# Splitting late tokens and branches on ScalarE and VectorE, and rounding slabs in the attentions' last steps

## The diff under test

The late tokens are split in four pieces of two tiles: ScalarE makes the high parts during the memory projection, VectorE the low parts in the last four of its top-k steps. Their buffers move into `squares` and into `hn` itself. The branches are split in twelve such pieces during the gates stage. GpSimd keeps only transfers and memsets there. ScalarE rounds the first two slabs of `xq` in the last two steps of the sparse attention, and the first two of the gates in the last two steps of the memory attention; VectorE makes their low parts as they come. The loops that read `xq` and the gates are written out.

```diff
-        late_x = (rounded("late_x_high", w_at + 14848, KT, T), rounded("late_x_low", w_at + 12800, KT, T))
+        branches = (A[:, 24:32, :], Bq[:, 16:24, :], C[:, 0:8, :])
+        late_x = (placed("late_x_high", squares_at, KT, T), placed("late_x_low", hn_at, KT, T))
...
-                pool.wait_ge(c.sem("split_used"), stream.split[f"mem{l}"] + 16)
-                nc.gpsimd.tensor_copy(late_x[0][:, :, :], hn[:, :, :]).then_inc(*po.count("late_high", l))
-                pool.wait_ge(*c.at("late_high", l))
-                nc.gpsimd.tensor_tensor(late_x[1][:, :, :], hn[:, :, :], late_x[0][:, :, :], ALU.subtract).then_inc(*po.count("late_split", l))
-
-                for b, src in enumerate((A[:, 24:32, :], Bq[:, 16:24, :], C[:, 0:8, :])):
-                    if b == 0:
-                        pool.wait_ge(*c.at("sparse_done", l))
-                    else:
-                        pool.wait_ge(*c.empty((("xa", l), "mixed", 3)))
-                    nc.gpsimd.tensor_copy(branch_x[b][0][:, :, :], src).then_inc(*po.count("branch_high", (l, b)))
-                    pool.wait_ge(*c.at("branch_high", (l, b)))
-                    nc.gpsimd.tensor_tensor(branch_x[b][1][:, :, :], src, branch_x[b][0][:, :, :], ALU.subtract)\
-                        .then_inc(*po.count("branch_split", (l, b)))
...
# TensorE
-                pe.wait_ge(*c.at("late_split", l))
+                pe.wait_ge(*c.at("late_split", (l, 3)))
-                        pe.wait_ge(*c.at("branch_split", (l, i)))
+                        pe.wait_ge(*c.at("branch_split", (l, i, 3)))
...
# ScalarE, memory projection (q is the slab whose high part was just made)
+                    if 6 <= q < 10:
+                        pair = slice(2 * q - 12, 2 * q - 10)
+                        af(late_x[0][:, pair, :], hn[:, pair, :], ACT.Copy).then_inc(*sc.count("late_high", (l, q - 6)))
+                xq_high = round_high(sc, stream, f"xq{l}", ring, mem_w[0])
+
+                def beside_sparse(u):
+                    mod_rows(u < 11 and (u + 1) % 2)
+                    if u >= 9:
+                        xq_high(u - 9, 0)
+                att_scalar(sc, ("sa", l), sa_units(l), P_of, PT_of, mx, smx, beside=beside_sparse)
+                xq_high(2, 0)
+                for i in range(8):
+                    act.wait_ge(c.sem("split_used"), stream.split[f"xq{l}"] + i + 1)
+                    af(C[:, i, :], c.banks[(stream.phases[f"xq{l}"][1] + i) % RING][:, 0:T], ACT.Copy).then_inc(*sc.emptied((f"xq{l}", l, i)))
+                    if i + 3 < 8:
+                        xq_high(i + 3, 0)
...
+                gates_high = round_high(sc, stream, f"gates{l}", ring, gates_w[0])
+
+                def beside_memory(u):
+                    mod_rows(u < 6 and (u + 1) % 2)
+
+                    if u >= 5:
+                        gates_high(u - 5, 0)
+                att_scalar(sc, ("xa", l), xa_units(l), P_of, PT_of, mx, smx, 1.0 / 16, beside_memory)
+                gates_high(2, 0)
+                for i in range(24):
+                    act.wait_ge(c.sem("split_used"), stream.split[f"gates{l}"] + i + 1)
+                    af(A[:, i, :], c.banks[(stream.phases[f"gates{l}"][1] + i) % RING][:, 0:T], ACT.Sigmoid, bias=v["b_gate"][:, 24 * l + i:24 * l + i + 1])\
+                        .then_inc(*sc.emptied((f"gates{l}", l, i)))
+                    if i + 3 < 24:
+                        gates_high(i + 3, 0)
+                    if 2 <= i < 14:
+                        b, j = (i - 2) // 4, (i - 2) % 4
+                        af(branch_x[b][0][:, 2 * j:2 * j + 2, :], branches[b][:, 2 * j:2 * j + 2, :], ACT.Copy).then_inc(*sc.count("branch_high", (l, b, j)))
...
# VectorE, in the step of the top-k that reads memory slab i, and in the gates
+                    if i >= 12:
+                        pair = slice(2 * i - 24, 2 * i - 22)
+                        dve.wait_ge(*c.at("late_high", (l, i - 12)))
+                        tt(late_x[1][:, pair, :], hn[:, pair, :], late_x[0][:, pair, :], ALU.subtract).then_inc(*ve.count("late_split", (l, i - 12)))
...
-                split_gemm_rest(ve, stream, f"gates{l}", ring, gates_w, tt)
+                dve.wait_ge(*c.full((("xa", l), "turned", 3)))
+                gates_low = round_low(ve, stream, f"gates{l}", ring, gates_w, tt)
+                for q in range(24):
+                    gates_low(q, 0)
+                    if 5 <= q < 17:
+                        b, j = (q - 5) // 4, (q - 5) % 4
+                        dve.wait_ge(*c.at("branch_high", (l, b, j)))
+                        pair = slice(2 * j, 2 * j + 2)
+                        tt(branch_x[b][1][:, pair, :], branches[b][:, pair, :], branch_x[b][0][:, pair, :], ALU.subtract).then_inc(*ve.count("branch_split", (l, b, j)))
```

More of the change, by code:

```diff
@@ L2213, in _ @@
                     af(vtok[:, kt, h0 * P:(h0 + 4) * P], ps[:, :], ACT.Copy).then_inc(*sc.emptied(("mvt", l, j)))
-                att_scalar(sc, ("xa", l), xa_units(l), P_of, PT_of, mx, smx, 1.0 / 16, lambda u: mod_rows(u < 6 and (u + 1) % 2))
-                split_gemm_read(sc, stream, f"gates{l}", l, lambda i, ps: af(tile_of(A, i), ps[:, 0:T], ACT.Sigmoid, bias=v["b_gate"][:, bass.ds(24 * l + i, 1)]),
-                                round_high(sc, stream, f"gates{l}", ring, gates_w[0]))
+                gates_high = round_high(sc, stream, f"gates{l}", ring, gates_w[0])
[14 more added lines that the diff above has]
+                        af(branch_x[b][0][:, 2 * j:2 * j + 2, :], branches[b][:, 2 * j:2 * j + 2, :], ACT.Copy).then_inc(*sc.count("branch_high", (l, b, j)))
                 copy_slab = round_high(sc, stream, f"branch{l}", ring, gates_w[0])
```

## What the kernel has to compute

```python
for l in range(DEPTH):                      # DEPTH = 2
    h = rmsnorm(x, norm_mix[l])
    (dq, dk, dv, dz, db, da, sq, sk, sv, iq, ik, iw, xq, gl) = jnp.split(h @ w_in[l], split_pts, axis=-1)
    o_dn = deltanet_branch(dq, dk, dv, dz, db, da, conv_w[l], a_log[l], dt_bias[l], dn_norm[l])
    o_sa = dsa_branch(sq, sk, sv, iq, ik, iw, positions)
    o_xa = memory_branch(xq, rmsnorm(mem, norm_mem[l]), w_mem_kv[l])
    gates = jax.nn.sigmoid((gl.reshape(b, s, N_BRANCH, d) + b_gate[l]).astype(jnp.float32)).astype(x.dtype)
    merged = (gates[:, :, 0] * (o_dn @ w_branch[l, 0])
              + gates[:, :, 1] * (o_sa @ w_branch[l, 1])
              + gates[:, :, 2] * (o_xa @ w_branch[l, 2]))
    x = x + merged @ w_out[l]
    h = rmsnorm(x, norm_ffn[l])
    gt, up = jnp.split(h @ w_ffn_in[l], 2, axis=-1)
    x = x + (jax.nn.silu(gt) * up) @ w_ffn_out[l]
```

## Where the time went without the edit

| | |
|---|---|
| time, median of three runs | 4020.31 us (4015.95 to 4021.83) |
| profiled execution | 4011.43 us, span 4009.6 us |
| PE busy | 3748.8 us, 93% |
| DVE busy | 2341.3 us, 58% |
| ACT busy | 1764.5 us, 44% |
| POOL busy | 67.1 us, 2% |
| mean granted TensorE clock | 0.969 |

### One profiled run, no edit

How to read it: one execution, slowest core, us unless ns; L and a number is a source line. 1 busy time by engine, 2 the same in 40 slices (tenths; PEclk the granted TensorE clock), 3 DMA queues, 4 the chain that set the end, 5 groups by cost and what they waited for, 6 DMA issues and landing times.

```text
span 4009.6 us, 62974 instructions
## 1 busy us (share of the span) xinstructions
PE 3748.8 (93%) x23922; PEld 3193.2 (80%) x23922; DVE 2341.3 (58%) x3627; ACT 1764.5 (44%) x2602; POOL 67.1 (2%) x32
## 2 busy tenths in 40 slices
PE   8999899999999999999687999999899999999998
PEld 7977679999997678999575999995787877676655
DVE  7565545755645564665436466532455554688887
ACT  5522244444642234344224344434344444577776
POOL 0000020000000011000000000000000000000000
PEclk9999999999999999999898999999899999999999
DMA  5421445454441344555220455541255555699996
GB/s 204 145 98 53 157 132 174 155 185 157 160 143 54 113 149 137 167 183 184 71 68 1 162 181 176 182 130 51 83 185 173 184 173 184 205 331 338 337 341 254
DMA packets 181883, 657.67 MB, mean 164 GB/s; under 512 B 20208, under 2 KB 22256, under 8 KB 181056
## 3 DMA queue, kind: packets, MB, share of 16 engines
q1 hardware_dynamic: 180576, 648.39, 47.7%
q0 software_dynamic: 1120, 6.67, 0.5%
HBM read 653.92 MB, written 1.05 MB: 163 GB/s over the span
## 4 chain that ended last, share of the span: by engine, by line
PE 85%; DVE 10%; ACT 3%; issue 2%; DMA 0%; ACTq 0%; DVEq 0%; POOL 0%; SPq 0%
PE bank L765 14%; PE bank L767 13%; PE bank L766 13%; PE bank L1126 5%; PE bank L1128 5%; PE bank L1127 5%; PE bank L1647 4%; PE bank L383 3%; PE bank L1150 3%; PE bank L1152 3%; PE bank L1151 3%; PE bank L590 1%; PE bank L348 1%; DVE moe_w_low L1249 1%; PE bank L611 1%
## 5 line engine op out<-in xcount | busy, mean ns | idle before, releaser
L1249 DVE TENSOR_TENSOR moe_w_low<-ring,moe_w_high 128x1024 fp32r<-128x1024 f32 x528 | 639.9, 1224 | 261.5 <-ACT moe_w_high L1189 252.8
L1189 ACT ACTIVATE moe_w_high<-ring 128x1024 fp32r<-128x1024 f32 x528 | 555.9, 1060 | 327.4 <-PE bank L1128 215.7
L802 DVE TENSOR_TENSOR gates_w_low<-ring,gates_w_high 128x1024 fp32r<-128x1024 f32 x244 | 319.1, 1314 | 236.3 <-ACT gates_w_high L787 236.1
L1126 PE MATMUL bank<-moe_w_high,picked_high 128*128 128x512 f32 (+4 forms) x968 | 389.9, 403 | 27.1 <-DVE moe_w_low L1249 27.1
L1128 PE MATMUL bank<-moe_w_high,picked_low 128*128 128x512 f32 (+4 forms) x968 | 382.7, 395 | 0.0
L1127 PE MATMUL bank<-moe_w_low,picked_high 128*128 128x512 f32 (+4 forms) x968 | 382.1, 395 | 0.0
L787 ACT ACTIVATE gates_w_high<-ring 128x1024 fp32r<-128x1024 f32 x244 | 256.5, 1055 | 250.7 <-PE bank L767 250.7
L765 PE MATMUL bank<-first_x_high,first_w_high 128*128 128x256 f32 x848 | 244.8, 289 | 1.3 <-DVE first_w_low L802 1.1
L767 PE MATMUL bank<-first_x_low,first_w_high 128*128 128x256 f32 x848 | 242.3, 286 | 0.0
L766 PE MATMUL bank<-first_x_high,first_w_low 128*128 128x256 f32 x848 | 242.3, 286 | 0.0
L1126 PEld LDWEIGHTS bank<-moe_w_high,picked_high 128*128 128x128 f32 (+4 forms) x968 | 164.6, 170 | 90.3 <-DVE moe_w_low L1249 32.7
(11 more groups left out here) (480 smaller groups left out, 9521.3 us busy)
## 6 DMA issues: line engine op xcount, KB each, us to landing
ring<-in_moe SPq DMA_DIRECT2D x528, 512.0 KB, 4.9
ring<-in_w_in SPq DMA_DIRECT2D x186, 512.0 KB, 3.3
ring<-in_w_ffn SPq DMA_DIRECT2D x132, 512.0 KB, 3.3
ring<-in_even_ffn SPq DMA_DIRECT2D x132, 512.0 KB, 3.3
ring<-in_mod_w SPq DMA_DIRECT2D x96, 512.0 KB, 3.3
ring<-in_w_branch SPq DMA_DIRECT2D x48, 512.0 KB, 3.3
ring<-in_w_mem SPq DMA_DIRECT2D x32, 512.0 KB, 3.4
ring<-in_even_in SPq DMA_DIRECT2D x20, 512.0 KB, 3.3
```

Of the source, the lines that this page charges most:

```text
L802: subtract(low[:, s % 3, :], ring[:, g % RING, :], high[:, s % 3, :], ALU.subtract)\
L1126: mm(out, xh, wh, start=i == 0, stop=False)
L1189: nc.scalar.activation(high[:, (s0 + q) % 3, :], ring[:, (g0 + q) % RING, :], ACT.Copy).then_inc(c.sem("high_ready"), 1)
L1249: tt(low[:, (s0 + q) % 3, :], ring[:, (g0 + q) % RING, :], high[:, (s0 + q) % 3, :], ALU.subtract)\
```

## On the chip

Run time went down by 0.9%.

The changed kernel took 3983.35 us (median of four runs, 3980.24 to 3987.29) against 4020.7 us for the kernel before, a ratio of 0.991 (95% interval 0.9898 to 0.9922). Measured once more in another session it took 3978.56 us against 4018.57 us, a ratio of 0.9903 (0.9889 to 0.9917). It is 37 to 40 us faster.

A forecast was written before the change was run, and what follows sets the result against it. TensorE, busy almost all the time, was taken to bound the kernel. Three losses sum to 20.5 us per layer, 41 us for both, less about 1 us: 3980 us predicted, range 3970 to 3995.

The forecast's parts named there:

- three losses per layer: Before the first softmax 5.9 us, behind the sparse attention 6.2 us, behind the memory attention 8.4 us; 20.5 us per layer.
- VectorE's mask step runs beside GpSimd and delays the first softmax; 5.9 us go.: Behind the memory projection: 4.57 us mask step beside GpSimd, TensorE waits 3.63 us, then 16 slow products; some 5.9 us go.
- TensorE waits until the first three slabs are rounded, in turn: Behind each attention: TensorE waits for three slabs rounded in turn, VectorE's roundings beside GpSimd's; early rounding nearly removes the losses.
- Behind the sparse attention 6.2 us go.: Stretch behind the sparse attention: 171 products in 26.9 us against 0.121 us each, a loss of 6.2 us that should nearly vanish.
- Behind the memory attention 8.4 us go.: Stretch behind the memory attention: 73 products in 17.2 us at clock 0.80, a loss of 8.4 us that should nearly vanish.
- The pieces in the gates cost nothing.: Gates stage: twelve pieces of about 0.7 us fit beside ScalarE's 29.1 us and VectorE's 24.7 us busy of 60 us.
- the forecast's way to 4034 us: Slab roundings delay the attention's last copies, added pieces fall on TensorE's path: 55 us lost against 41 won; slower 0.02.
- About 1 us is taken back by the last outputs, read behind a rounding.: End of the attentions: the last outputs' reading now stands behind a rounding; about 1 us off the 41 us gain.

## Afterwards

### Why the prediction was right in its sum, and which steps missed

The prediction was 3980 us (3970 to 3995), from three losses per layer that the change takes away, 20.5 us in sum; the time was 3983.35 us, and 3978.56 us in the second session. The stretches that hold the losses, from the memory projection's first product to the output projection's, became 21.5 and 21.1 us shorter in the two layers.

The main cause of the gain is that TensorE, which bounds the kernel, no longer waits for VectorE's low parts and the first softmax at three places per layer, and no longer runs at a lower clock behind these waits. GpSimd's rounding instructions had held VectorE's instructions up there, and the slabs behind both attentions had been rounded only when those were over. The kernel before, behind the first layer's memory attention: the timeline, and the tile of the low parts with the shortest, median and longest one in ns.

```profile
587.50 1.89 POOL L1605 CAST sparse_high<-arena 128x2048 fp32r<-128x2048 f32 x1 [52.78 <-ACT arena L737]
588.42 18.20 DVE L802 TENSOR_TENSOR gates_w_low<-ring,gates_w_high 128x1024 fp32r<-128x1024 f32 x6 [11.14 <-ACT gates_w_high L787]
589.47 5.42 POOL L1607 TENSOR_TENSOR sparse_low<-arena,sparse_high 128x2048 fp32r<-128x2048 f32 x1
590.52 0.58 PE L765 MATMUL bank<-late_x_high,gates_w_high 128*128 128x256 f32 x1 [3.72 <-DVE gates_w_low L802]
594.83 2.89 POOL L1605 CAST memory_high<-arena 128x2048 fp32r<-128x2048 f32 x1
597.80 5.46 POOL L1607 TENSOR_TENSOR memory_low<-arena,memory_high 128x2048 fp32r<-128x2048 f32 x1
604.50 0.35 PE L765 MATMUL bank<-late_x_high,gates_w_high 128*128 128x256 f32 x1 [2.18 <-DVE gates_w_low L802]
```

```profile
L802 DVE TENSOR_TENSOR gates_w_low<-ring,gates_w_high x6: 1214/2481/5579, 588.4 to 605.4; 128x1024 fp32r<-128x1024 f32 x6
```

In the changed kernel no low part of the gates takes more than 1.23 us, and the gates' first product follows without a wait in this layer:

```profile
579.10 1.23 DVE L802 TENSOR_TENSOR gates_w_low<-ring,gates_w_high 128x1024 fp32r<-128x1024 f32 x1 [7.20 <-ACT gates_w_high L787]
581.25 1.22 DVE L802 TENSOR_TENSOR gates_w_low<-ring,gates_w_high 128x1024 fp32r<-128x1024 f32 x1 [0.93 <-ACT gates_w_high L787]
581.34 0.36 PE L765 MATMUL bank<-late_x_high,gates_w_high 128*128 128x256 f32 x1
```

Moving the late tokens' split alone made the two layers' stretches 12.6 us shorter (620.5 to 607.9 us). On top of it, moving the branch splits off GpSimd gives 588.7 us, the early rounding 585.6 us, both 577.9 us. Singly the two are worth 19.2 and 22.3 us, together 30.0 us: 11.5 us are counted in both, since a slab rounded ahead is not missed while VectorE is held, and a VectorE that isn't held fills the gap sooner.

**"VectorE's mask step runs beside GpSimd and delays the first softmax; 5.9 us go."** Right, mechanism and size. The step of 128x256 took 4.57 us beside GpSimd's 4.51 us and takes 0.29 us alone; the stretch from the attention's first product to its last became 6.3 us shorter (46.94 us with a gap of 3.84 us, to 36.75 us without one). With this split alone moved the kernel took 4005.58 us against 4016.84 us. The Trainium skill, on the page "SBUF — State Buffer", section "Who interferes with whom", says that VectorE and GpSimd share a port pair as an exclusive lock, and that of two instructions which use it the one that comes second is blocked until the first is through. The trace agrees: GpSimd's instruction began 0.10 us ahead of VectorE's step, and the step ended at 490.37 us, 0.16 us behind the end of GpSimd's instruction.

**"TensorE waits until the first three slabs are rounded, in turn."** Misread: it waited for the first alone. Behind the memory attention the first low part, of 2.05 us, ended at 590.47 us and the first product began at 590.52 us, while the third low part ended at 598.80 us. In this layer the later slabs cost waits of their own within the stages, 1.09 us in `xq` and 2.18 us in the gates. The prediction's losses were taken from the length of whole stretches and hold these waits too, all but 0.5 us, so the sum hardly suffered.

**"Behind the sparse attention 6.2 us go."** Right: 3.84 us of gap and 2.7 us in `xq` (25.76 to 23.10 us), 6.5 us; in the second layer about 6 us.

**"Behind the memory attention 8.4 us go."** Right in mechanism, mis-sized by 1.5 us in the first layer: 3.8 us in the attention with its gap (34.32 to 30.52 us) and 6.1 us in the gates (77.53 to 71.46 us), 9.9 us. The estimate looked at the stage's first 13.5 us alone, to 604.00 us, and the wait of 2.18 us ran on for 0.5 us more. The rest was priced at 0.121 us a product, as in the kernel before; a slab of 24 products takes 2.86 us after (68.60 us for 24) and took 2.89 us before (60.69 us for the last 21), 0.7 us over 24 slabs. Why it is faster no run here shows. In the second layer it is 8.9 us: 2.8 us (34.36 to 31.57 us) and 6.1 us (77.54 to 71.47 us).

**"The pieces in the gates cost nothing."** Right. The low parts of the gates stay at 1.22 to 1.23 us, and TensorE waits for none of them within the stage. With the pieces back on GpSimd the same stage's low parts took up to 5.60 us, and the kernel 3989.06 us against 3978.56 us in the same rounds. Nor did the late tokens' pieces lie on TensorE's path, as the forecast's way to 4034 us had it: the memory projection beside which they run took 51.07 us before and 51.08 us after. The page "GPSIMD Engine Reference" of the Trainium skill, section "4.1 Engine selection", gives element-wise work of two inputs to VectorE, as about twice as slow on GpSimd. The trace is near that: a low half of 128x2048 took 4.51 to 5.49 us on GpSimd, and the four pieces of 0.69 us that replace it take 2.8 us.

**"About 1 us is taken back by the last outputs, read behind a rounding."** Near in size, 1.4 us, but all of it in the second layer, and hardly by the rounding. In the first layer the first product of `xq` began at 527.70 us without a wait, ahead of the attention's last copy (528.12 us), and that of the gates likewise. In the second layer, in both profiled executions of the changed kernel, TensorE waits 0.63 and 0.77 us for the last copy:

```profile
1466.53 0.36 ACT L737 ACTIVATE arena<-bank 128x256 f32<-128x256 f32 x1
1466.98 0.36 PE L765 MATMUL bank<-late_x_high,mem_w_high 128*128 128x256 f32 x1 [0.63 <-issue]
1521.41 0.60 ACT L737 ACTIVATE arena<-bank 128x512 f32<-128x512 f32 x1 [0.41 <-PE bank L611]
1522.14 0.38 PE L765 MATMUL bank<-late_x_high,gates_w_high 128*128 128x256 f32 x1 [0.77 <-ACT arena L737]
```

Each first product begins 0.1 us behind the end of a copy; for the first of the two the view names no releaser. The copies themselves take 0.36 and 0.60 us. The first begins 0.18 us behind the attention's last product, with a rounding ahead of it, and the second 0.04 us, with ScalarE idle ahead of it: the rounding delays the reading by about 0.1 us in one of the two places. Why the first layer is spared no run here shows.

**The clock** was part of each term. In the kernel before it was granted at 0.93, 0.93 and 0.96 in sparse attention, `xq` and gates, behind waits of 3.6 to 3.8 us; the changed kernel has 1.00, 1.00 and 0.99. In the first layer's four stages, from sparse attention to gates, TensorE's idle time fell by 14.6 us, and the same products took 8.2 us less of its busy time. With the early rounding undone the wait of 2.77 us behind the sparse attention left the stage at 1.00, while behind the 3.0 us ahead of the gates the next 16 us had 0.89.

In the first layer the three terms make 22.7 us, 1.2 us more than the stretch became shorter. The difference came back in the branch projections: behind the same wait of 2.86 us their first two slabs took 8.47 us at a granted clock of 0.64, where they had taken 7.32 us at 0.77. It was so in both profiled executions of the changed kernel; with the early rounding undone the same two slabs took 5.83 us at 1.00. What decides this no run here shows. That the first layer's stretch moved within 1 us of the forecast 20.5 us is luck in part: 1.5 us too little behind the memory attention and 1.2 us that came back nearly cancel.

The whole time moved by 37 to 40 us, a little less than the 42.6 us of the stretches. The interval of the second session, 0.9889 to 0.9917 of 4018.57 us, is 33 to 45 us and holds it; that of the first, 31 to 41 us, ends just short of it. Outside the stretches nothing shows that a part is given back: the changed kernel's two profiled executions agree within 0.02 us in both stretches and differ by 9.2 us outside them (3407.4 and 3398.2 us), with the same instructions.

### What to carry to other kernels

An engine with 2% of busy time can set the pace of the one that bounds the kernel, when its instructions hold up a third engine exactly where a stage begins: look for an instruction that takes several times its usual length, and for what ended when it did. Where a dense stage follows a serial one, prepare its first pieces while the serial stage's last units run, and put the work that has no hurry into the dense stage, where the helpers idle. Two remedies for one wait are not worth their sum: have one undone at a time, and all but one.

### What was not expected

Over seven profiled executions of five kernels, the first product of the memory projection, ahead of every changed instruction, began at 432.4 to 439.9 us. The page's windows of these same 424 us, before and after (last columns: granted clock, DMA share, GB/s):

```profile
0.00:424.00 424.00, 384.51 (x2895) 339.36 (x2896) 255.17 (x477) 171.32 (x279) 1.96 (x7) 0.98 0.38 126
```

```profile
0.00:424.00 424.00, 385.31 (x2864) 343.26 (x2864) 255.25 (x477) 170.58 (x277) 1.94 (x7) 0.96 0.37 122
```

The clock was granted differently in the same code from one execution to the next, and 31 products fewer were through. The kernel with the branch splits on GpSimd had medians of 3982.72 and 3989.06 us in two sessions, on two chips, the changed kernel 3983.35 and 3978.56 us. Differences of 0.1 to 0.2% between sessions hid a loss of 10.5 us that runs side by side and the lengths of the stages both showed.
